# Eight-core hybrid attention block: the forgetting pairs' gates projected in their own unit, the gates' running sums dealt between projections

## The chip, the cores and the metric

The kernel runs as one program on all 8 cores of one Trainium2 chip. Each core computes half of the query blocks of one of the four sequences. The metric is the device time of the slowest core in microseconds (us), lower is better.

## What is computed

One decoder layer with two attention branches side by side, cut here to what matters:

```python
u = rmsnorm(h, pre_norm_g)
(cq, ckv, k_pe_raw, z_mla, fq, fk, fv, f_logit, z_fox, gate_a, gate_b) = split(u @ w_in)
q, kv from rmsnorm(cq) @ w_uq, rmsnorm(ckv) @ w_ukv        # latent branch (MLA), 16 heads
y_mla = (causal_attention(q_m, k_m, v_mla) * silu(z_mla)) @ w_br_mla
log_f = log_sigmoid(f_logit + fox_forget_b)                # forgetting branch (FoX), 16 heads
cum   = cumsum(log_f)                                      # over the positions
y_fox = (causal_attention(fq, fk, fv, logits += cum[t] - cum[s]) * silu(z_fox)) @ w_br_fox
mixed = (sigmoid(gate_a) * y_mla + sigmoid(gate_b) * y_fox) @ w_out
h = h + rmsnorm(mixed, post_norm_g)
```

## The kernel before

**Stages.** A preamble normalises 33 blocks of 128 tokens, transposes them into `uT` and computes the latent projections, to about 165 us. Then 16 **units** follow, alternately a pair of latent heads (`mla` true) and a pair of forgetting heads: latent 0, FoX 0, latent 1, FoX 1 and so on to FoX 7. The branch projections and the output close it, from about 1756 us.

**A unit** consists of 72 **groups** (G0 to G71 in unit 0, G72 on in FoX 0, G216 on in FoX 1). A group is 1,024 score columns in one `ST` buffer of two (L628, TensorE, mostly two matmuls of 512 columns), one exponential of 128x1024 (L803, ScalarE) and, three groups later (`LAG`), the value matmuls of the same columns into `OP` (L645). Groups on the diagonal are masked by GpSimd (L1216). The groups come in 8 sets (query tile M of four, head of two) with 3, 7, 11 or 15 groups for M = 0, 1, 2, 3; unit 0 takes M = 1, 0, 1, 0, 2, 3, 2, 3, the others 2, 1, 2, 1, 0, 3, 0, 3. After the last values of a set VectorE normalises it in four steps (L973, L975, L977, L981, `vector_norm`) and GpSimd multiplies it with the gate (L1249). The first value matmul of a set waits until the set two before it, in the same one of two `OP` buffers, is normalised.

**Filler.** Between the score and value matmuls of each group TensorE works at projections for the heads to come: k, v, q and z (the gate) for token classes c = 0 to 3. k and v of FoX take 33 blocks of 128 tokens with 8 matmuls per output; q and z are 8 matmuls of 512 columns per class (L577 k, L582 v, L586 q, L557 z); the latent ones need fewer matmuls, except z (L563 k, L567 v, L571 q, L557 z). Results go to the two `PJ` banks in turn, and the next user of a bank waits until VectorE has copied it out (L836, two casts of 64x512 for k and q, one for v). A gate goes through a tanh on ScalarE (L745, one buffer `TH`) and a multiply on VectorE (L927). Every engine runs its instructions in the order of one plan.

**The planner** (`attention_plan`): `filler` lists the items of a unit, `columns` prices them (columns of the matmuls plus `COPY_COLS`: 3,300 for k and q, 2,000 for v, 1,640 for z, 2,560 in all for a `cum` step) and `place` hands out, after each group, as much as has fallen due when the whole sum with 8 x 5,600 for the normalisations is spread over 69 of the 72 groups. In a latent unit the items are k and v of the same FoX pair for classes 0 to 2, then q and z for classes 0 to 2. In a FoX unit they are its class 3 (k, v, q, z) and then all classes of the next latent pair, with weight loads between them.

**The running sums** of the forget gates are made once, in unit 0, by 17 `cum` steps that stand together behind latent class 3 and ahead of the FoX projections. Step 0 is an exponential and a logarithm on ScalarE (L796, L798), step 1 a multiply, a scan and a subtraction on VectorE (L1007, L1010, L1013), steps 2 and 3 are float32 matmuls (L655, L656) whose results VectorE copies; behind step 3 VectorE splits the sums into three bf16 parts (L1036 to L1053, `vector_cum_split`). Steps 4 to 16 each transpose up to four blocks (L661), copy them to a buffer `TKS` and store it to DRAM (L1348, SyncE). Two `TKS` buffers take turns, so each copy waits for the store two steps before. After the last store four loads (L1339, L1340) bring the rows of the first pair into `KF` and `QXF`, and GpSimd waits for step 16 before it writes the ones of the last `VF` blocks (L1107).

Of the kernel before, what the change touches and what calls it, by code (L numbers as in the profile page):

```python
# [8 lines left out]
BF16 = mybir.dt.bfloat16  # L9
# [68 lines left out]
CUM_STEPS = 17  # L78
# [45 lines left out]
def of_class(mla, pair, c, kinds):  # L124
    out = []
    for kind in kinds:
        if kind == "k":
            out += [("k", mla, pair, c, t) for t in K_TOK[c]]
        elif kind == "v":
            out += [("v", mla, pair, c, b) for b in V_BLK[c]]  # L130
        else:
            out.append((kind, mla, pair, c, c))
    return out


def attention_plan():
# [71 lines left out]
    def filler(at):  # L208
        mla, pair = UNITS[at]
        items, held = [], []  # L210
        if mla:
            if at == 0:
                items += of_class(True, 0, 3, "kvqz") + [("latent_weights", 1)]
                items += [("cum", k) for k in range(CUM_STEPS)]
            for c in range(3):
                items += of_class(False, pair, c, "kv")
            for c in range(3):
                items += of_class(False, pair, c, "qz")
        else:
            if pair == 7:  # L220
                items.append(("branch_weights", 0))
            items += of_class(False, pair, 3, "kvqz")
            if pair < 7:
                items.append(("weights", pair + 1))
                for c in range(4):
                    items += of_class(True, pair + 1, c, "kvqz")
                if pair < 6:
                    items.append(("latent_weights", pair + 2))
            else:
                items += [("branch_weights", 1), ("branch_weights", 2)]  # L230
                held += [("branch", True, k // 4, k % 4, k) for k in range(EARLY_BRANCH)]
        return items, held

    late = []
    for at, (mla, pair) in enumerate(UNITS):
        plan.append(("unit", (mla, pair)))
        items, held = filler(at)
# [30 lines left out]
def build_program(known):  # L268
# [31 lines left out]
    def sb(name, shape, dt):  # L300
        return es.enter_context(nc.sbuf_tensor(name, list(shape), dt))
# [4 lines left out]
    def view(base, byte_off, shape, dt):  # L306
        esz = 2 if dt == BF16 else 4
        n = int(np.prod(shape[1:]))
        a = base[:, byte_off // 2: byte_off // 2 + n * esz // 2]
        if dt == F32:  # L310
            a = a.bitcast(F32)
        if len(shape) == 3:
            a = a.rearrange("p (a b) -> p a b", a=shape[1])
        return a
# [4 lines left out]
    REGF = sb("REGF", [128, 20928], BF16)  # L319
# [66 lines left out]
    C8, R1 = LFv, INC  # L386
    HI = view(REGF, 30720, [128, 16, NB], BF16)
    MID = view(REGF, 31776, [128, 16, NB], BF16)
    TKS = [view(REGF, 6400 + 1024 * i, [128, 512], BF16) for i in range(2)]

    OGA = view(REGM, 0, [128, 8, NOWN], BF16)
    MT = view(REGM, 32768, [128, 8, NOWN], BF16)
# [12 lines left out]
    PJX = [PJ[0][:, :], PJ[1][:, :], ST[0][:, 1, :], ST[1][:, 1, :]]  # L405
    FB = [(ST[0][:, 0, :], ST[0][:, 1, :]), (ST[1][:, 0, :], ST[1][:, 1, :]), (OP[0][:, :], PJX[0]), (OP[1][:, :], PJX[1])]

    def signal(name):
        return Signal(nc, es, name, known)
# [11 lines left out]
    csn_in = signal("csn_in")  # L421
    kp_saved = [signal("kpe_rows_saved%d" % i) for i in range(2)]
    kpe_in = [signal("kpe_rows_in%d" % i) for i in range(2)]
    tk_saved = [signal("tk_rows_saved%d" % i) for i in range(2)]
    bias_in = signal("bias_rows_in")
    og_saved = [signal("og_rows_saved%d" % i) for i in range(2)]
    oga_in = [signal("oga_in%d" % i) for i in range(2)]
# [14 lines left out]
    te, se, ve, ae, ge = nc.tensor, nc.sync, nc.vector, nc.scalar, nc.gpsimd  # L442
    qt, qs, qv, qa, qg = Queue(te), Queue(se), Queue(ve), Queue(ae), Queue(ge)
# [22 lines left out]
    def cum_matmul_cols(k):  # L466
        return ((0, 495), (495, 33))[k]

    def cum_rows(k):
        if k < 9:  # L470
            return TKsrc, 4 * k, min(4, NB - 4 * k), TKd[0:64, 4 * k * 128:(4 * k + min(4, NB - 4 * k)) * 128]
        g0 = 4 * (k - 9)
        return TQsrc, g0, 4, TKd[64:128, g0 * 128:(g0 + 4) * 128]
# [361 lines left out]
    def vector_copy(out, in_, *event):  # L835
        ve.tensor_copy(out=out, in_=in_).then_inc(*dve_done.up(*event))  # L836
# [81 lines left out]
    def vector_proj(p, sz):  # L918
# [12 lines left out]
        if not p.mla and p.pair == 0:  # L931
            vector_after_sums(p)
# [22 lines left out]
    def vector_after_sums(p):  # L955
        if p.kind in "qz":
            qv.wait_ge(dve_done, "sums")
        if p.c == 3:
            for i in range(2):
                qv.wait_ge(tk_saved[i], "all")  # L960

    def vector_norm(G, sz):
# [41 lines left out]
    def vector_cum(step, u):  # L1004
        if step == 1:
            qv.wait_ge(act_done, "lf")
            ve.scalar_tensor_tensor(out=LFv, in0=LFv, scalar=-1.0, in1=valid_t[:, :].unsqueeze(1).broadcast_to([128, 16, NB]), op0=ALU.mult, op1=ALU.mult).then_inc(*dve_done.up("lfv"))  # L1007
            qv.wait_ge(dve_done, "lfv")
            qv.wait_ge(pool_done, "seg")
            ve.tensor_tensor_scan(out=INC.rearrange("p a b -> p (a b)"), data0=SEG.rearrange("p a b -> p (a b)"), data1=LFv.rearrange("p a b -> p (a b)"),  # L1010
                                  initial=0.0, op0=ALU.mult, op1=ALU.add).then_inc(*dve_done.up("inc"))
            qv.wait_ge(dve_done, "inc")
            ve.tensor_tensor(out=INC, in0=INC, in1=LFv, op=ALU.subtract).then_inc(*dve_done.up("ex"))  # L1013
        elif step in (2, 3):
            u, b = u
            k = step - 2
            c0, cn = cum_matmul_cols(k)
            qv.wait_ge(proj_done, u)
            vector_copy(CUM.rearrange("p a b -> p (a b)")[:, c0:c0 + cn], PJX[b][:, 0:cn], ("cum", u))
            if k == 1:  # L1020
                vector_cum_split(u)
        elif step >= 4:
            u, b = u
            k = step - 4
            src, g0, nb, rows = cum_rows(k)
            qv.wait_ge(proj_done, u)
            if k >= 2:
                qv.wait_ge(tk_saved[k % 2], k - 2)
            vector_copy(TKS[k % 2][0:64, 0:nb * 128], PJX[b].bitcast(BF16)[0:64, 0:nb * 128], ("cum", u))
            dve_done.value["rows", k] = dve_done.count  # L1030
            if step == CUM_STEPS - 1:
                dve_done.value["sums"] = dve_done.count
# [298 lines left out]
    def sync_bias_rows(pair):  # L1331
        if pair:
            qs.wait_ge(scores_done, last_score[False, pair - 1])
        else:
            for i in range(2):
                qs.wait_ge(tk_saved[i], "all")
        for hi in range(2):
            h = 2 * pair + hi
            se.dma_start(out=KF[hi][64:68, :], in_=TKd[4 * h:4 * h + 4, :]).then_inc(*bias_in.up((pair, hi), 16))  # L1339
            se.dma_start(out=QXF[hi][64:68, :], in_=TKd[64 + 4 * h:64 + 4 * h + 4, 0:NOWN]).then_inc(*bias_in.up(pair if hi else (pair, 2), 16))  # L1340

    def sync_attention():
        for what, it in plan:
            if what == "cum" and it[0] >= 4:
                k = it[0] - 4
                src, g0, nb, rows = cum_rows(k)
                qs.wait_ge(dve_done, ("rows", k))
                se.dma_start(out=rows, in_=TKS[k % 2][0:64, 0:nb * 128]).then_inc(*tk_saved[k % 2].up("all" if k >= CUM_STEPS - 6 else k, 16))  # L1348
                if k == CUM_STEPS - 5:
                    sync_bias_rows(0)  # L1350
            elif what == "value" and it.last and it.head == 1:
                key = (it.mla, it.pair, it.M)
                for head in range(2):
                    qs.wait_ge(pool_done, ("og", it.mla, it.pair, head, it.M))
                se.dma_start(out=ogd[0 if it.mla else 1, it.pair, :, it.M * 512:(it.M + 1) * 512], in_=OGS[it.M % 2]).then_inc(*og_saved[it.M % 2].up(key, 16))
                if it.M == 3 and not it.mla and it.pair < 7:
                    sync_bias_rows(it.pair + 1)
                if it.M == 3 and it.pair == 7:
                    sync_outputs_back(0 if it.mla else 1)

    def sync_outputs_back(which):
        qs.wait_ge(values_done, last_score[which == 0, 7])
        for M in (0, 3):
            qs.wait_ge(og_saved[M % 2], (which == 0, 7, M))
        for pair in range(8):
            se.dma_start(out=(OGA, OGB)[which][:, pair, :], in_=ogd[which, pair, :, :]).then_inc(*oga_in[which].up(pair, 16))
# [17 lines left out]
    def sync_program():  # L1384
        sync_preamble()
        sync_attention()
        sync_output()
# [14 lines left out]
def program():  # L1402
    if "nc" not in _CACHE:
        _, es0, values = build_program({})
        nc, es, _ = build_program(values)
        _CACHE["keep"] = (es0, es)
        _CACHE["nc"] = nc
    return _CACHE["nc"]
# [63 lines left out]
```

## Time and profile before

| | before |
|---|---|
| median of 3 runs | 2017.32 us (2015.97 to 2018.75) |
| the profiled execution | 2013.08 us |
| its span (slowest core, core 3) | 2012.0 us; the others 2004.9 to 2011.0 us |
| TensorE busy | 1862.4 us, 93% |
| ScalarE busy | 1339.6 us, 67% |
| VectorE busy | 921.5 us, 46% |
| GpSimd busy | 464.9 us, 23% |

Times in the rows count from the start of the span. A matmul row in the order of time gives start, length and count of a merged stretch; its length has the drain of the last matmul in it, so the work of a stretch is read from start to the next start. What stands in square brackets is the idle time ahead of a row and what ended it.

### The profile page before, as it was taken

To read this page: it belongs to the slowest core of one execution; us is meant where nothing else is said; L and a number is where in the kernel's file an instruction comes from. 1 tells how busy PE (TensorE), PEld (TensorE's weight loads), DVE (VectorE), ACT (ScalarE), POOL (GpSimd) and SP (SyncE) were. 2 spreads that over 40 slices of the span, in tenths; PEclk is the share of its full clock that TensorE was granted. 3 is DMA by queue.
4 is the path that set the end of the run, shared out by engine and by line. 5 is a ranking of instruction groups with operands and counts; after the bars stand their busy time and mean duration, and the time that the engine had idled before them with its cause. 6 is when DMAs were issued, how large, how long until landed. Compare 5 with 4: busy or idle time off the path is not lost.

```text
span 2012.0 us, 34435 instructions; the slowest of 8 cores (2004.9 to 2012.0 us)
## 1 busy us (share of the span) xinstructions
PE 1862.4 (93%) x11239; PEld 948.9 (47%) x11239; DVE 921.5 (46%) x1523; ACT 1339.6 (67%) x1569; POOL 464.9 (23%) x735
## 2 busy tenths in 40 slices
PE   3666999999999999999999999999999999899998
PEld 2443544454445444544554454445444544444443
DVE  5566435543643364446444633564355433222127
ACT  3784677777777777778777877777778776511123
POOL 4674112111211121111111111221121112112432
PEclk9897999999999999999999999999999999999999
DMA  5642001000110010000001000100010013065318
GB/s 157 166 113 38 25 4 30 17 7 6 27 18 6 6 27 18 6 14 19 17 9 25 9 15 9 25 14 12 6 29 9 7 44 83 3 139 104 54 23 292
DMA packets 47085, 82.07 MB, mean 41 GB/s; under 512 B 10816, under 2 KB 24640, under 8 KB 46720
## 3 DMA queue, kind: packets, MB, share of 16 engines
q1 hardware_dynamic: 32016, 56.43, 9.2%
q0 software_dynamic: 14896, 23.43, 7.8%
q8 instruction: 96, 1.57, 0.3%
q14 instruction: 77, 0.63, 0.1%
HBM read 85.17 MB, written 18.11 MB: 51 GB/s over the span
## 4 chain that ended last, share of the span: by engine, by line
PE 78%; DVE 9%; issue 5%; ACT 4%; POOL 2%; DMA 2%; SPq 0%; DVEq 0%; ACTq 0%; POOLq 0%
PE ST L628 20%; PE OP L645 20%; PE PJ L582 6%; PE PJ L577 5%; PE PJ L557 5%; DVE REGM L836 3%; PE PJ L586 3%; PE ST L692 2%; PE OP L690 2%; PE PJ L692 2%; PE ST L690 2%; ACT PTR L803 2%; PE PJ L498 1%; PE ST L707 1%; DVE SM L973 1%
## 5 line engine op out<-in xcount | busy, mean ns | idle before, releaser
L803 ACT ACTIVATE PTR<-ST 128x1024 bf16<-128x1024 f32 x1152 | 1150.4, 1024 | 391.2 <-PE ST L628 372.8
L836 DVE CAST REGF<-PJ 64x512 bf16<-64x512 f32 (+2 forms) x280 | 183.2, 654 | 454.3 <-PE PJ L582 183.8
L645 PE MATMUL OP<-PTR,REGF 128*128 128x512 bf16 (+3 forms) x1344 | 343.7, 348 | 11.4 <-POOL PTR L1216 8.9
L628 PE MATMUL ST<-REGM 128*128 128x512 bf16 (+3 forms) x1344 | 346.0, 351 | 8.5 <-ACT PTR L803 7.6
L628 PE MATMUL ST<-REGF 68*128 68x512 bf16 (+3 forms) x1344 | 344.2, 348 | 3.7 <-ACT PTR L803 0.7
L645 PE MATMUL OP<-PTR,REGM 128*128 128x512 bf16 (+3 forms) x1344 | 344.9, 350 | 2.3 <-DVE SM L981 2.3
L1216 POOL TENSOR_SCALAR_AFFINE_SELECT PTR<-PTR 128x128 bf16<-128x128 bf16 (+1 forms) x256 | 104.1, 407 | 739.8 <-ACT PTR L803 734.7
L645 PEld LDWEIGHTS OP<-PTR,REGF 128*128 128x128 bf16 x1344 | 124.1, 97 | 140.1 <-issue 18.9
L645 PEld LDWEIGHTS OP<-PTR,REGM 128*128 128x128 bf16 x1344 | 125.2, 98 | 130.3 <-issue 11.6
L628 PEld LDWEIGHTS ST<-REGF 68*128 68x128 bf16 x1344 | 118.2, 97 | 129.2 <-issue 35.9
L628 PEld LDWEIGHTS ST<-REGM 128*128 128x128 bf16 x1344 | 115.3, 98 | 126.7 <-issue 48.2
L836 DVE CAST REGM<-PJ 64x512 bf16<-64x512 f32 (+3 forms) x253 | 162.8, 653 | 22.5 <-PE PJ L571 14.0
L582 PEld LDWEIGHTS PJ<-WT,uT 128*128 128x128 bf16 x2112 | 131.1, 98 | 36.5
L582 PE MATMUL PJ<-WT,uT 128*128 128x128 bf16 x2112 | 145.1, 219 | 0.0
L1249 POOL TENSOR_TENSOR SM<-SM,REGM 64x512 bf16<-64x512 f32 x64 | 73.7, 1151 | 279.3 <-DVE SM L981 279.3
L577 PE MATMUL PJ<-uT,WT 128*128 128x512 bf16 (+1 forms) x576 | 136.7, 361 | 0.5 <-DVE REGF L836 0.5
L557 PE MATMUL PJ<-uT,WT 128*128 128x512 bf16 x488 | 128.7, 379 | 8.8 <-DVE REGM L836 8.8
L1249 POOL TENSOR_TENSOR SM<-SM,REGF 64x512 bf16<-64x512 f32 x64 | 73.6, 1151 | 251.9 <-DVE SM L981 222.5
L973 DVE STREAM_TRANSPOSE SM<-OP 64x512 f32<-64x512 f32 x128 | 91.2, 712 | 70.0 <-PE OP L645 67.9
L977 DVE STREAM_TRANSPOSE SM<-R 64x512 f32<-64x512 f32 x128 | 90.3, 706 | 13.5
L981 DVE TENSOR_TENSOR SM<-OP,SM 64x512 f32<-64x512 f32 x128 | 88.1, 688 | 17.8 <-DVE SM L977 11.1
L498 PE MATMUL PJ<-REGF,uT 128*128 128x176 bf16 (+1 forms) x264 | 50.5, 345 | 44.4 <-ACT uT L723 35.9
(168 smaller groups left out, 1628.9 us busy)
## 6 DMA issues: line engine op xcount, KB each, us to landing
REGF<-xl SPq DMA_DIRECT2D x33, 512.0 KB, 3.9
WT<-w_grp POOLq DMA_DIRECT2D x56, 256.0 KB, 6.5
og_rows<-SM SPq DMA_DIRECT2D x64, 128.0 KB, 1.7
REGM<-xl SPq DMA_DIRECT2D x16, 512.0 KB, 5.7
out<-REGF SPq DMA_DIRECT2D x22, 256.0 KB, 3.7
REGM<-og_rows SPq DMA_DIRECT2D x8, 512.0 KB, 9.3
REGF<-og_rows SPq DMA_DIRECT2D x8, 512.0 KB, 16.0
out<-SM SPq DMA_DIRECT2D x10, 256.0 KB, 3.1
```

The lines of the kernel that those rows point to most:

```text
L557: t = te.matmul(out, lhsT=(WZM if p.mla else WF["z"])[:, c, :], rhs=urhs(c, p.i), start=(c == 0), stop=(c == 7))
L577: t = te.matmul(out[:, 0:tn], lhsT=WF["k"][:, c, :], rhs=uT[:, c, t0:t0 + tn], start=(c == 0), stop=(c == 7))
L582: t = te.matmul(out[:, j * 128:(j + 1) * 128], lhsT=uT[:, cc, blk * 128:(blk + 1) * 128], rhs=WF["v"][:, cc, :], start=(cc == 0), stop=(cc ...
L628: t = te.matmul(ST[s][:, bank, at:at + n], lhsT=key_block(G, blk)[0:rows, :], rhs=query_tile(G)[0:rows, G.M * 512 + off:(G.M + 1) * 512], ...
L645: t = te.matmul(OP[G.slot_o][:, off:512], lhsT=value_block(G, blk), rhs=PT[G.n % 4][:, c0:c0 + n], start=(G.first and j == 0), stop=(G.las ...
L803: ae.activation(out=PT[it.n % 4], in_=ST[it.n % 2][:, :, :].rearrange("p a b -> p (a b)"), func=AF.Exp, scale=float(MLA_SCALE if it.mla el ...
L836: ve.tensor_copy(out=out, in_=in_).then_inc(*dve_done.up(*event))
L973: ve.transpose(out=RT[drow, :], in_=OP[G.slot_o][drow, :]).then_inc(*dve_done.up(("rt0",) + key))
L977: ve.transpose(out=RT[drow, :].rearrange("p (b c) -> p b c", c=32), in_=R16[drow, :].unsqueeze(2).broadcast_to([64, 16, 32])).then_inc(*dv ...
L981: ve.tensor_tensor(out=TMP[orow, :], in0=OP[G.slot_o][orow, :], in1=RT[drow, :], op=ALU.mult).then_inc(*dve_done.up(("norm",) + key))
L1216: ge.affine_select(out=p, in_=p, pattern=[[0, len(at)], [1, 128]], compare_op=ALU.is_ge, fill=0.0, base=0, channel_multiplier=-1).then_inc ...
L1249: ge.tensor_tensor(out=OGS[slot][orow, :], in0=TMP[orow, :], in1=(SZM if it.mla else SZF)[orow, tok], op=ALU.mult).then_inc(*pool_done.up( ...
```

## The change

Three things change. In a latent unit the items after k and v are only q of classes 0 to 2; the gates z of the FoX pair for classes 0, 1 and 2 move into the FoX unit of the same pair, z 2 and z 1 ahead of class 3's k, v, q, and z 0 and z 3 behind. In unit 0 the `cum` steps are dealt out: step 0 first of all, step 1 behind latent k, steps 2 and 3 behind latent v, steps 4 to 16 one behind each of the first 13 of the 14 FoX k and v items. The stores have four buffers `TKS` instead of two (the two new ones in the class 3 part of the second `KF` tile), with four semaphores.

```diff
             if at == 0:
-                items += of_class(True, 0, 3, "kvqz") + [("latent_weights", 1)]
-                items += [("cum", k) for k in range(CUM_STEPS)]
+                k, kk, v, vv, q, z = of_class(True, 0, 3, "kvqz")
+                items += [("cum", 0), k, kk, ("cum", 1), v, vv, ("cum", 2), ("cum", 3), q, z, ("latent_weights", 1)]
+            first = [it for c in range(3) for it in of_class(False, pair, c, "kv")]
+            for e, it in enumerate(first):
+                items.append(it)
+                if at == 0 and e < CUM_STEPS - 4:
+                    items.append(("cum", 4 + e))
             for c in range(3):
-                items += of_class(False, pair, c, "kv")
-            for c in range(3):
-                items += of_class(False, pair, c, "qz")
+                items += of_class(False, pair, c, "q")
         else:
             if pair == 7:
                 items.append(("branch_weights", 0))
-            items += of_class(False, pair, 3, "kvqz")
+            items += of_class(False, pair, 2, "z") + of_class(False, pair, 1, "z") + of_class(False, pair, 3, "kvq")
+            items += of_class(False, pair, 0, "z") + of_class(False, pair, 3, "z")
...
-    TKS = [view(REGF, 6400 + 1024 * i, [128, 512], BF16) for i in range(2)]
+    TKS = [view(REGF, at, [128, 512], BF16) for at in (6400, 7424, 14848, 15872)]
...
             qv.wait_ge(proj_done, u)
-            if k >= 2:
-                qv.wait_ge(tk_saved[k % 2], k - 2)
-            vector_copy(TKS[k % 2][0:64, 0:nb * 128], PJX[b].bitcast(BF16)[0:64, 0:nb * 128], ("cum", u))
+            if k >= 4:
+                qv.wait_ge(tk_saved[k % 4], k - 4)
+            vector_copy(TKS[k % 4][0:64, 0:nb * 128], PJX[b].bitcast(BF16)[0:64, 0:nb * 128], ("cum", u))
...
```

The other places follow the four semaphores.

## Rows read from the trace of the kernel before

**Rows 1.** The page: TensorE's busy tenths in 40 equal slices of the span
```profile
PE   3666999999999999999999999999999999899998
```

**Rows 2.** Windows of units: width, busy us of each engine (count), clock, DMA share, GB/s
```profile
165.32:292.58 127.26, 113.56 (x712) 58.51 (x712) 58.50 (x97) 78.53 (x81) 28.16 (x36) 0.92 0.14 26
...
386.44:485.52 99.08, 96.78 (x641) 51.43 (x641) 38.14 (x62) 73.44 (x76) 17.57 (x28) 1.00 0.06 12
485.52:579.39 93.87, 89.80 (x523) 44.15 (x524) 55.23 (x88) 73.59 (x78) 17.87 (x28) 1.00 0.09 18
```

**Rows 3.** TensorE in order of time, unit 0, around the running sums
```profile
183.23 1.01 PE L628 MATMUL ST<-REGM 128*128 128x512 bf16 x2 [2.87 <-ACT PTR L803]
...
185.73 1.99 PE L655 MATMUL PJ<-REGF,tri_f 128*128 128x495 f32 x2 [0.63 <-DVE REGF L1013]
...
198.90 0.60 PE L661 MATMUL PJ<-ident_bf,REGF 128*64 128x128 bf16 x4 [6.11 <-DVE REGF L1053]
...
218.17 0.38 PE L661 MATMUL PJ<-ident_bf,REGF 128*64 128x128 bf16 x4 [1.08 <-DVE REGF L836]
```

**Rows 4.** VectorE in order of time, unit 0
```profile
182.63 0.71 DVE L1007 SCALAR_TENSOR_TENSOR REGF<-REGF,valid_t 128x528 f32<-128x528 f32 x1 [2.20 <-ACT REGF L798]
...
191.46 0.43 DVE L1036 TENSOR_SCALAR REGF<-REGF 128x528 f32<-128x528 f32 x1
...
207.84 0.74 DVE L836 COPY REGF<-PJ 64x512 bf16<-64x512 bf16 x2 [2.67 <-DMA tk_rows<-REGF]
```

**Rows 5.** ScalarE in order of time, unit 0
```profile
167.30 1.94 ACT L803 ACTIVATE PTR<-ST 128x1024 bf16<-128x1024 f32 x2
...
179.52 0.65 ACT L796 ACTIVATE REGF<-FLh 128x528 f32<-128x528 f32 x1
180.24 1.28 ACT L798 ACT_TABLE_LOAD   x1
181.53 0.64 ACT L798 ACTIVATE REGF<-REGF 128x528 f32<-128x528 f32 x1
```

**Rows 6.** Windows of 5 us in unit 0, columns as in rows 2
```profile
165.00:170.00 5.00, 3.65 (x16) 1.66 (x17) 2.99 (x6) 3.65 (x4) 4.40 (x7) 0.61 0.68 89
...
175.00:180.00 5.00, 5.00 (x32) 2.75 (x31) 1.07 (x3) 3.70 (x5) 1.54 (x5) 1.00 0.15 30
...
185.00:190.00 5.00, 4.37 (x7) 1.63 (x7) 3.47 (x6) 0.42 (x1) 2.16 (x3) 0.50 0.39 52
...
200.00:205.00 5.00, 5.00 (x27) 2.03 (x24) 2.80 (x7) 2.07 (x3) 1.44 (x2) 0.63 0.10 26
```

**Rows 7.** TensorE in order of time, unit FoX 1 and the start of latent 2
```profile
515.61 0.60 PE L645 MATMUL OP<-PTR,REGF 128*128 128x512 bf16 x2
516.22 0.59 PE L628 MATMUL ST<-REGF 68*128 68x512 bf16 x2
...
520.14 0.38 PE L567 MATMUL PJ<-WT,REGM 128*128 128x128 bf16 x4 [0.88 <-DVE REGM L836]
...
534.12 0.38 PE L567 MATMUL PJ<-WT,REGM 128*128 128x128 bf16 x4 [0.69 <-DVE REGM L836]
...
545.37 1.02 PE L557 MATMUL PJ<-uT,WT 128*128 128x512 bf16 x4 [1.26 <-DVE REGM L836]
546.23 0.60 PE L628 MATMUL ST<-REGF 68*128 68x512 bf16 x2
...
584.80 0.60 PE L645 MATMUL OP<-PTR,REGF 128*128 128x384 bf16 x4 [1.37 <-POOL PTR L1216]
```

**Rows 8.** VectorE in order of time, unit FoX 1
```profile
513.25 0.69 DVE L927 SCALAR_TENSOR_TENSOR REGF<-SM,PJ 128x512 bf16<-128x512 f32 x1 [3.15 <-ACT SM L745]
...
516.73 0.72 DVE L973 STREAM_TRANSPOSE SM<-OP 64x512 f32<-64x512 f32 x1
...
518.79 0.68 DVE L981 TENSOR_TENSOR SM<-OP,SM 64x512 f32<-64x512 f32 x1 [0.17 <-DVE SM L977]
...
543.83 1.40 DVE L836 CAST REGM<-PJ 64x512 bf16<-64x512 f32 x2
```

More of the change, by code:

```diff
@@ L423, in build_program @@
     kpe_in = [signal("kpe_rows_in%d" % i) for i in range(2)]
-    tk_saved = [signal("tk_rows_saved%d" % i) for i in range(2)]
+    tk_saved = [signal("tk_rows_saved%d" % i) for i in range(4)]
     bias_in = signal("bias_rows_in")
@@ L958, in vector_after_sums @@
         if p.c == 3:
-            for i in range(2):
+            for i in range(4):
                 qv.wait_ge(tk_saved[i], "all")
@@ L1334, in sync_bias_rows @@
         else:
-            for i in range(2):
+            for i in range(4):
                 qs.wait_ge(tk_saved[i], "all")
@@ L1347, in sync_attention @@
                 qs.wait_ge(dve_done, ("rows", k))
-                se.dma_start(out=rows, in_=TKS[k % 2][0:64, 0:nb * 128]).then_inc(*tk_saved[k % 2].up("all" if k >= CUM_STEPS - 6 else k, 16))
+                se.dma_start(out=rows, in_=TKS[k % 4][0:64, 0:nb * 128]).then_inc(*tk_saved[k % 4].up("all" if k >= CUM_STEPS - 8 else k, 16))
                 if k == CUM_STEPS - 5:
```

## The prediction

> **What bounds the kernel now.** The page comes first: from the fifth slice on TensorE's digit stays at 8 or 9 [rows 1]. Then windows by unit show what kind of bound it is. A latent unit lasts 99.1 us with TensorE busy for 96.8, a FoX unit 93.9 with 89.8; ScalarE has 73 to 74 us of work in either, VectorE 38 and 55 [rows 2]. TensorE is the bound and the other engines can only hurt by making it wait. Unit 0 is the exception: 127.3 us with 113.6 busy, at a mean clock of 0.92 [rows 2]. So two questions are put to the order of time: what does TensorE wait for inside a FoX unit, and what in unit 0.
>
> In unit 0 the reader sees single waits around the running sums: 2.87 us for an exponential that stands behind the logarithm, 0.63 for the scan's end, 6.11 for the split, then 1.08 and three smaller ones (0.52, 0.28, 0.52) while the rows go out [rows 3]. Their sum is 12.0 us. Behind the two long ones the clock is at half, 0.50 where it was 1.00 before them, and again a mean of 0.63 behind the split [rows 6]. The order of time has slow matmuls from 183.2 to about 189.5 and from 198.9 to about 203.7, 11.1 us at 1.2 instead of 2.4 GHz, of which half, 5.5, is lost. The sums cost 17.5 us beyond their own work.
>
> In a FoX unit the starts of the stretches leave 6.8 us of gaps in all. Waits for a `PJ` bank are 0.88, 0.69 and 1.26 by the rows (1.05, 0.84 and 1.43 from end of work to next start) and some smaller ones [rows 7]. Others are runs of groups without filler: four matmuls take 0.87 us, less than an exponential's turn (1.94 us for two, so 0.97 each [rows 5]), and a second such group starts 0.17 us late, as at 516.22 [rows 7]. A latent unit leaves 4.4 us, of which 1.4 is a mask that GpSimd brings late at its start [rows 7].
>
> **The gates' move, work.** Three gates are 24 matmuls of 512 columns. Four of them reach from 545.37 to 546.23, 0.215 us each [rows 7], so 5.15 us leave each latent unit and 5.15 us enter each FoX unit: nothing in sum over the 8 pairs. ScalarE's three tanh and VectorE's three multiplies (0.69 each [rows 8]) move along: VectorE in FoX goes from 55 to 57 us in a longer unit. The weight loads of the next pair, issued by GpSimd, come 6 groups later (their use is still over 40 groups off); no mask stands between the new place and the next two groups. The gates are due before the normalised values meet them: z 2 is done in the second group of the unit, the first product with it follows in the fourteenth; z 0 is done in the 20th group, its product in the 42nd. q of class 2 becomes the last item of the latent unit, but it is still due by its 69th group, so three groups cover its copies. All this is priced at nothing; if the last cover were gone it would cost two casts, 1.4 us, per pair.
>
> **The gates' move, waits.** I worked out the new order from the planner's prices. What falls due per group rises in FoX from (153,800 + 44,800) / 69 = 2,878 columns to 3,128, and sinks in latent units from 2,500 to 2,251. Groups without filler fall from 24 to 17 in a FoX unit, and runs of two or more of them from 9 to 3: about 1.1 us of gaps less at 0.17 each. In latent units they go from 25 to 27, with one run of 6 in place of one of 5: 0.2 us more, and one 0.33 us wait for a normalisation less since a v copy instead of a k copy is ahead of it. That is nothing in sum.
>
> Then the `PJ` waits, walked through with the rows' durations: a group is 0.87 us, a gate is copied 1.96 us after its last matmul, a k or the first half of q takes 1.41 us of VectorE, v 0.70, a normalisation 2.7 (516.73 to 519.47) [rows 8]. The waits of now sit where a normalisation is followed by a copy that TensorE is about to need; that is how the cast at 543.83 ends the wait of 545.37. In the new order four places come out late: latent k directly behind z 3, in the next group instead of the second next (1.96 less 1.08, so 0.9); z of latent class 0, three groups behind a normalisation and a q copy (1.2; today it stands clear of one); the first value of a set behind two k copies (0.6); the second half of q of class 1 behind two normalisations (1.35, in place of today's 1.43). The waits of 1.05, 0.84, 0.35, 0.53 and 0.39 go. The walk leaves 5.0 us of gaps instead of 6.8. I allow 0.5 of waits that a walk does not see, about one of the size of today's smaller ones (0.35 to 0.53), and take -1.3 us per FoX unit. Bounds: all `PJ` waits gone with the bare runs, -3.7 - 1.1 = -4.8; today's four larger ones doubled, +3.7 - 1.1 = +2.6. Taken for FoX 0 to 6, the forecast is -9.1 us; FoX 7 has other filler behind its 24th group and is taken at nothing.
>
> **The running sums.** (a) The logarithm. Step 0 now stands behind the very first exponential. Two exponentials ran there in a row from 167.30 [rows 5]; now the second waits for 0.65 + 1.28 + 0.64 us (exponential, table load, logarithm [rows 5]) and ends at about 172.1 instead of 169.2. TensorE needs it for the fourth group's scores and waits from 169.3 on: 2.85 us, just the 2.87 of today. But this stretch is at half clock anyway (0.61 in the first 5 us, 1.00 from 175 on [rows 6]), and the clock rose at about 172.7; a wait at 169 to 172 delays that by some 4 us, 1 us more than what the half clock took there before in work. Start: +3.9. Gone from 180 to 190: 2.87 + 0.63 of waits and 3.1 of half clock, -6.6. The number of table loads doesn't change: the gate of latent class 3 now pays the one that the first gate of FoX paid.
>
> On table loads, ScalarE: Activation LUTs (What ACT_TABLE_LOAD costs) of the Trainium skill puts a switch of sets at 1.283 us of load and as much again of drain. This case's trace has the 1.28 and no such gap, since the load starts 0.08 us behind the end of an activation and ends at the next one's start [rows 5]; by the page the wait at the start would be 1.4 us longer, by the rows it isn't, and I go by the rows.
>
> (b) The split. The split takes VectorE from 191.46 to 198.76, 7.3 us, and still stands in one piece [rows 4]. TensorE no longer runs into it at once: transposes come 10 groups behind step 3. But latent q and z stand between, and z's bank is copied out by VectorE behind the split. Step 3's copy ends at about 180.5 in the new order, the split at 187.8, q's first copies at 189.2; TensorE reaches z (four groups and 0.9 us of q later) at 185.6: 3.6 us of wait. The normalisation of the first set, also queued behind, makes the fifth set's first values wait: 1.4. With up to 2.5 of half clock behind it, as today [rows 6], this is 7.5 us against today's 6.11 + 2.5 = 8.6: -1.1.
>
> (c) The rows. Copies waited for the stores, 2.67 us at a time [rows 4], and TensorE for the copies, 2.4 us in sum [rows 3] with the smaller ones named above. With four buffers and two to four groups between the steps all of it goes: -2.4. GpSimd's ones wait for step 16, which moves from group 25 to group 56; they take 1.5 us, and no value needs them before group 74. The bias rows follow 16 groups ahead of their use, over 20 us; a store took 2 us. Nothing.
>
> Sum for unit 0: 3.9 - 6.6 - 1.1 - 2.4 = -6.2 us. Bounds: all 17.5 gone but a start of 3.5, -14; the split's wait as long as today and a second fall of the clock behind the normalisation, +2.
>
> **Sum.** -6.2 - 9.1 = -15.3 us. The profiled execution: span 2012.0 to 1996.7, with the 1.1 us around it 1997.8. The median of the runs is 0.2% above that execution, so 2017.3 - 15.3 = 2002.0.
>
> **Rivals.**
> 1. Only one part pays. The waits of a FoX unit stay as they are but move, and the sums give 6: 2011; or the split stalls z as long as the transposes before and FoX gives 9: 2008. For it: both walks find old waits replaced by new ones at similar places. Chance 0.2.
> 2. Nothing to be measured (a run can tell 0.2%, 4 us, from no change): 2013 to 2021. Work only changes its unit, TensorE stays at 97%. For it: [rows 2]. Chance 0.18.
> 3. Slower. VectorE's queue in the FoX unit becomes the bound of its light stage. The projections for the next latent pair now have 46 groups instead of 52 and fall due 9% faster per group, with groups close to 1 us and a k item of 1.4 us on VectorE plus a normalisation of 2.7 every set. It decides where k or q copies stand behind a normalisation, and from the point where a unit gains more than 1.1 us of such waits. With today's larger ones doubled it is +2.6 x 7 = +18, less 6 in unit 0: 2029; with half of that 2020. Against it: VectorE is at 59% of a FoX unit now [rows 2]. Chance 0.17.
>
> TensorE: Matmul & The Clock Gate (What's actually happening) of the Trainium skill says that the slow clock is the default and that activity releases it. By that an idle stretch where the clock is low anyway postpones the release; by the rows' own count the price is the 1 us of (a), and if the release came a whole slow stretch (4.8 us, as behind the split) later it would be 2.4, which the range holds.
>
> Chances: forecast 0.45 (1994 to 2007), rivals 0.2, 0.18, 0.17. Faster 0.64, same 0.19, slower 0.17. The range for 8 in 10 is 1991 to 2021: it takes in rivals 1 and 2 and the near part of rival 3, and on the low side half of what the bounds allow.
>
> **What would show it.** Unit 0 from 127.3 to about 116 us (5.2 of it the three gates), with one TensorE wait of about 2.9 at 170, one of 3 to 4 at z of latent class 3 ended by VectorE's casts, none for `tk_rows`. Latent units at 94.0 instead of 99.1, FoX units at about 97.7 instead of 93.9; above 99 the FoX walk is wrong. The wait ahead of latent z (545.37 now) should move to q of class 1. It is all wrong if the last FoX q copies hold up the first scores of FoX units, or if a gate's tanh delays the exponentials that TensorE waits for.

## The result: slower by 0.3%, and the profile after

The changed kernel is slower: the ratio to the kernel before is 1.0032, with a 95% interval of 1.0021 to 1.0043, some 6.5 us. The profiled execution took 2022.18 us against 2013.08. The forecast was 2002, faster, with a chance of 0.64. Both kernels had runs in which the cores of a die ran at a lower clock; the ratio leaves these out, and so do all below.

The page of the changed kernel, with the line that answers to [rows 1], TensorE's busy tenths in 40 slices:

```profile
span 2021.1 us, 34243 instructions; the slowest of 8 cores (2015.8 to 2021.1 us)
...
PE   2667999999999999998999899989999999899998
```

Three slices in the middle, all but the last 5 us of them in FoX units, have fallen from 9 to 8. The windows by unit answer to [rows 2] (width, busy time of TensorE, weight loads, VectorE, ScalarE, GpSimd, then clock, DMA share, GB/s): unit 0, latent 1, FoX 1.

```profile
168.59:283.94 115.35, 104.91 (x676) 55.06 (x687) 59.59 (x94) 75.92 (x77) 28.61 (x36) 0.96 0.15 28
385.12:478.48 93.36, 90.57 (x606) 49.15 (x617) 36.09 (x59) 71.67 (x73) 17.58 (x28) 1.00 0.07 13
478.48:579.38 100.90, 93.61 (x537) 46.60 (x548) 57.31 (x91) 75.21 (x81) 17.84 (x28) 1.00 0.08 17
```

(The trace lacks some matmul records here, so the busy time is a little low; widths are not touched by that.) A unit is measured from the first score of its kind to the first of the next. Added up between the profiled executions:

| stretch | change, us | forecast, us |
|---|---|---|
| unit 0 | 127.26 to 115.35: -11.9 | -11.4 (5.15 of it gates) |
| FoX 0 to 6 | +51.1, 7.3 each (93.9 to 100.9 as a rule) | 3.85 each, +27.0 |
| latent 1 to 7 | -39.7, 5.7 each | 5.15 each, -36.1 |
| FoX 7 | 113.44 to 118.56: +5.1 | +5.15 |
| start of the first score, slowest core | 165.3 to 168.6: +3.3 | 0 |
| branches and output | 256.15 to 257.4: +1.3 | 0 |
| sum | +9.1 | -15.3 |

The first score lies between 161.8 and 167.1 us on the eight cores before and between 162.2 and 168.6 after, with the same median to 0.1, so the 3.3 us say only which core was the slowest. Without them +5.8 is left, which fits the ratio. Unit 0 came out as forecast, the latent units half a microsecond better each, and the loss is in the FoX units: each has 5.15 us of gate work more, and on top of it 1.9 us more of waits, where 1.3 us less was forecast.

TensorE in order of time in FoX 1 of the changed kernel answers to [rows 7]:

```profile
517.11 0.38 PE L567 MATMUL PJ<-REGM,WT 128*128 128x512 bf16 x1 [0.87 <-DVE REGF L931]
...
529.54 0.81 PE L561 MATMUL PJ<-uT,WT 128*128 128x512 bf16 x3 [1.64 <-DVE REGM L840]
...
539.55 0.59 PE L649 MATMUL OP<-PTR,REGF 128*128 128x512 bf16 x2 [0.65 <-DVE SM L985]
...
543.58 0.38 PE L575 MATMUL PJ<-REGM,WT 128*128 128x512 bf16 x1 [1.16 <-DVE REGM L840]
...
569.29 0.38 PE L571 MATMUL PJ<-WT,REGM 128*128 128x128 bf16 x4 [1.92 <-DVE REGM L840]
```

The first four are the four places that the walk named: latent k behind z 3 (L567), latent z of class 0 (L561), the first value of a set (L649), the second half of q of class 1 (L575). The walk had 0.9, 1.2, 0.6 and 1.35, counted from the end of the work to the next start; counted so, these rows give 1.04, 1.81, 0.82 and 1.33. The fifth, v of class 3, it does not name and so has at nothing; it is the largest, 1.92 by the row and 2.09 counted so. VectorE's order shows it, in the place of [rows 8]:

```profile
563.61 1.40 DVE L840 CAST REGM<-PJ 64x512 bf16<-64x512 f32 x2
565.04 0.71 DVE L977 STREAM_TRANSPOSE SM<-OP 64x512 f32<-64x512 f32 x1
...
567.01 0.69 DVE L985 TENSOR_TENSOR SM<-OP,SM 64x512 f32<-64x512 f32 x1
567.74 2.74 DVE L840 CAST REGM<-PJ 64x512 bf16<-64x512 f32 x4
```

The normalisation of a short set (565.04 to 567.70) stands between the copies of two k items. TensorE arrives at the second v item at about 567.2; the bank that it wants still holds the second k item, whose copy starts at 567.74.

### The profile page after: what moved, and what is told of

It reads as the page before. It is cut to its first block, busy times and chain, and to the rows that moved or that the text cites. A ratio compares the mean times of both kernels' runs of the same rounds, so it can differ in the third digit from the quotient of the medians.

```text
span 2021.1 us, 34243 instructions; the slowest of 8 cores (2015.8 to 2021.1 us)
## 1 busy us (share of the span) xinstructions
PE 1844.4 (91%) x11040; PEld 950.9 (47%) x11239; DVE 925.1 (46%) x1523; ACT 1337.8 (66%) x1568; POOL 462.8 (23%) x735
## 4 chain that ended last, share of the span: by engine, by line
PE 75%; DVE 10%; issue 6%; ACT 4%; DMA 3%; POOL 2%; DVEq 0%; SPq 0%; ACTq 0%; POOLq 0%
PE ST L632 20%; PE OP L649 19%; PE PJ L586 6%; PE PJ L581 5%; PE PJ L561 5%; DVE REGM L840 3%; PE PJ L590 3%; PE PJ L696 2%; PE ST L696 2%; PE ST L694 2%; PE OP L694 2%; PE PJ L502 2%; ACT PTR L807 2%; DVE SM L977 2%; DVE SM L981 2%
## 5 line engine op out<-in xcount | busy, mean ns | idle before, releaser
L649 PE MATMUL OP<-PTR,REGF 128*128 128x512 bf16 (+3 forms) x1272 | 328.4, 347 | 17.4 <-POOL PTR L1220 8.7
L632 PE MATMUL ST<-REGM 128*128 128x512 bf16 (+3 forms) x1297 | 335.1, 349 | 10.0 <-ACT PTR L807 5.9
L649 PE MATMUL OP<-PTR,REGM 128*128 128x512 bf16 (+3 forms) x1311 | 337.5, 349 | 4.6 <-POOL PTR L1220 1.5
L649 PEld LDWEIGHTS OP<-PTR,REGF 128*128 128x128 bf16 x1344 | 124.2, 97 | 142.5 <-issue 21.3
L649 PEld LDWEIGHTS OP<-PTR,REGM 128*128 128x128 bf16 x1344 | 125.7, 98 | 129.5 <-issue 9.0
L561 PE MATMUL PJ<-uT,WT 128*128 128x512 bf16 x488 | 127.9, 379 | 15.4 <-DVE REGM L840 15.4
```

Source lines behind the costliest of these rows:

```text
L561: t = te.matmul(out, lhsT=(WZM if p.mla else WF["z"])[:, c, :], rhs=urhs(c, p.i), start=(c == 0), stop=(c == 7))
L632: t = te.matmul(ST[s][:, bank, at:at + n], lhsT=key_block(G, blk)[0:rows, :], rhs=query_tile(G)[0:rows, G.M * 512 + off:(G.M + 1) * 512], ...
L649: t = te.matmul(OP[G.slot_o][:, off:512], lhsT=value_block(G, blk), rhs=PT[G.n % 4][:, c0:c0 + n], start=(G.first and j == 0), stop=(G.las ...
```

## The experiments

Unit lengths are from each profiled execution, medians of latent 1 to 6 and of FoX 1 to 6:

| kernel | ratio to before | interval | unit 0 | latent | FoX |
|---|---|---|---|---|---|
| before | 1 | | 127.3 | 99.1 | 93.9 |
| changed | 1.0032 | 1.0021 to 1.0043 | 115.4 | 93.4 | 100.9 |
| e1 sums only | 1.0014 | 1.0004 to 1.0024 | 129.0 | 99.2 | 93.9 |
| e2 gates only | 1.0118 | 1.0096 to 1.0139 | 125.3 | 93.6 | 101.1 |
| e3 four buffers only | 0.9985 | 0.9976 to 0.9995 | 124.4 | 99.3 | 93.9 |
| e4 changed, short normalisation | 0.9814 | 0.9800 to 0.9828 | 115.6 | 93.3 | 95.0 |
| e5 before, short normalisation | 0.9860 | 0.9844 to 0.9875 | 127.6 | 99.0 | 89.7 |
| e6 changed, gates priced 0 | 0.9925 | 0.9909 to 0.9941 | 114.8 | 93.5 | 97.7 |
| e7 before, gates priced 3,000 | 0.9941 | 0.9928 to 0.9954 | 126.2 | 98.1 | 92.4 |
| e8 e1, weights later | 0.9984 | 0.9975 to 0.9993 | 122.0 | 99.2 | 93.9 |
| e9 e8, dearer gates | 0.9876 | 0.9862 to 0.9890 | 120.6 | 97.7 | 92.1 |
| e10 e8, split in pieces | 0.9960 | 0.9947 to 0.9974 | 117.2 | 99.1 | 94.1 |
| e11 e9, split in pieces | 0.9853 | 0.9837 to 0.9870 | 117.1 | 97.7 | 92.3 |
| e12 e6, weights later, split in pieces | 0.9914 | 0.9900 to 0.9928 | 113.9 | 93.4 | 97.9 |

### The two parts alone: e1, e2, e3

e1 takes the gates' part back, e2 does it alone:

```diff
 # e1, against the changed kernel
-                items += of_class(False, pair, c, "q")
+                items += of_class(False, pair, c, "qz")
...
-            items += of_class(False, pair, 2, "z") + of_class(False, pair, 1, "z") + of_class(False, pair, 3, "kvq")
-            items += of_class(False, pair, 0, "z") + of_class(False, pair, 3, "z")
+            items += of_class(False, pair, 3, "kvqz")
 # e2, against the kernel before: the same lines the other way
```

> The running sums dealt out and the four TKS buffers, with every gate left in the latent unit. My theory: the whole loss of the changed kernel comes from the gates' move, and the sums pay. Unit 0 loses about 6.5 us against the 127.3 of before (to 120 to 122), latent and FoX units stay at 99.1 and 93.9, so the time is 6 to 7 us below that of before (ratio 0.997). Rival: the sums merely push their cost into FoX 0 or behind, then unit 0 is shorter but the ratio is 1.000 (within 0.001).

> The gates' move alone, with the running sums and the two TKS buffers as before. My theory: FoX units go to 100.9 us and latent ones to 93.4, each pair +1.3 to +1.6, FoX 7 and latent 7 together about -0.5; with 7 such pairs the time is 10 to 13 us above before (ratio 1.005 to 1.006). Rival (the sums' dealing does the harm, the gates' move is neutral): ratio 1.000 and FoX units near 99.

The FoX units tell the two apart at once: 93.9 us in e1, 101.1 in e2. The gates' move does that harm and the sums have no part in it. But e1 missed its number: alone, the dealt sums don't pay. Unit 0 takes 129.0 us, not 120 to 122. TensorE's two long waits in it:

```profile
191.66 0.58 PE L560 MATMUL PJ<-uT,WT 128*128 128x512 bf16 x1 [6.36 <-DVE REGM L839]
...
211.26 1.01 PE L648 MATMUL OP<-PTR,REGM 128*128 128x512 bf16 x2 [4.27 <-POOL PTR L1219]
```

The first is latent z behind the split: the wait of 6.11 us for the split is still there, now ahead of z. The second is new, a wait for GpSimd to mask a group. GpSimd in order of time shows why the mask was late:

```profile
205.22 0.62 POOL L1186 DMA_DIRECT2D WT<-w_ukv  x1
205.83 0.55 POOL L1187 DMA_DIRECT2D WT<-w_uq  x1
209.71 0.38 POOL L1194 TENSOR_SCALAR WT<-WT 128x64 bf16<-128x64 bf16 x1 [3.33 <-DMA WT<-w_uq]
210.20 0.60 POOL L1180 DMA_DIRECT2D WT<-w_grp  x1
210.81 1.39 POOL L1219 TENSOR_SCALAR_AFFINE_SELECT PTR<-PTR 128x128 bf16<-128x128 bf16 x3
```

The load of the next pair's latent weights now falls among the short sets, where masks are frequent, and GpSimd stands 3.33 us in the wait for its landing, with three masks queued behind. In the changed kernel TensorE's wait at this place is 1.45 us; its plan of unit 0, with the gates gone, is another. So the parts don't add: the dealing takes 10.0 us off unit 0 with the gates away (125.3 in e2 to 115.4) and adds 1.7 with the gates at home. In e2 the sums in one lump cost more than before, too: TensorE waits 2.75 us for the scan and 8.87 us for the split, where it was 0.63 and 6.11.

```profile
188.53 1.99 PE L656 MATMUL PJ<-REGF,tri_f 128*128 128x495 f32 x2 [2.75 <-DVE REGF L1014]
...
205.07 0.61 PE L662 MATMUL PJ<-ident_bf,REGF 128*64 128x128 bf16 x4 [8.87 <-DVE REGF L1054]
```

e2 is slower by 1.2%, twice the expectation. Its span is 21.7 us above that of before: unit 0 -1.9, FoX 0 to 6 +52.6, latent 1 to 7 -39.1, FoX 7 +5.1, the start +1.0 and 4.0 us behind the last unit. Those 4.0 us lie behind TensorE's work: its last stretch starts 17.7 us later than before, the span ends 21.7 us later. Near the end VectorE waits for a store of the output, which it does not at that place in the kernel before; why the store is late there is left open.

```profile
2027.60 0.69 DVE L1074 TENSOR_TENSOR REGF<-OP,REGM 128x512 f32<-128x512 f32 x1 [2.84 <-DMA out<-REGF]
```

e3 is the kernel before with four `TKS` buffers and the waits that go with them.

> The kernel before with four TKS buffers instead of two and nothing else. Theory: VectorE's waits for the stores go, and with them the 2.4 us for which TensorE waited in unit 0, ratio 0.999. Rival: the copies then wait for the transposes and the time stays, ratio 1.000; the two can't be told apart by the ratio, the waits tell them apart.

Unit 0 takes 2.9 us less and the waits of 0.52, 1.08 and 0.52 us are gone; the ratio agrees. It is the one part of the change that pays by itself.

### VectorE's queue: e4 and e5

In both, three of the four steps of a normalisation are left out in FoX 0 to 6, so these kernels don't compute the reference:

```diff
+        if G.mla or G.pair == 7:
             ve.transpose(out=RT[drow, :], in_=OP[G.slot_o][drow, :])...
             ve.reciprocal(...)
             ve.transpose(out=RT[drow, :]...)...
         ve.tensor_tensor(out=TMP[orow, :], in0=OP[G.slot_o][orow, :], in1=RT[drow, :], op=ALU.mult)...
```

> The changed kernel with three of the four VectorE steps of a normalisation left out in FoX 0 to 6 (the two transposes and the reciprocal; the last multiply stays, on stale factors), so each blocks VectorE 0.7 instead of 2.7 us. Theory: the waits for a PJ bank in the light stage of FoX units (1.8, 1.33, 2.08 us and the 0.8 for a first value) come from normalisations ahead of the copies; they fall to under 1 us together, FoX units go from 100.9 to 95.5 to 97 us. Rival (the copies themselves are too dense for VectorE, or ScalarE's tanh holds the scores up): FoX units stay above 99.

> The kernel before with the same three steps left out in FoX 0 to 6. Theory: its waits of 1.05, 0.84 and 1.43 us in FoX units go as well, FoX units go from 93.9 to about 90.5, and what is left between this kernel and the changed one with the same cut is the 5.15 us of gate matmuls per FoX unit, given back in the latent units: the two times differ by the 6 to 7 us that the sums pay, the changed one being faster. Rival: the gates' move costs its 1.9 us per FoX unit with short normalisations too, and the changed one is slower by 5 us or more.

The windows of a FoX unit, e4 and then e5:

```profile
475.76:570.70 94.94, 93.02 (x536) 46.81 (x547) 45.98 (x70) 75.22 (x81) 17.92 (x28) 1.00 0.09 18
```

```profile
483.09:572.79 89.70, 89.19 (x522) 44.35 (x523) 44.01 (x67) 73.43 (x78) 17.93 (x28) 1.00 0.09 19
```

94.94 less 89.70 is 5.24, the 5.15 us of 24 matmuls and hardly more. Both kernels gained more than expected: 95.0 us for 95.5 to 97, 89.7 for 90.5. With short normalisations the gates' move is neutral in a FoX unit, as the forecast's first term said; the 1.9 us exist only together with the 2.7 us blocks ahead of the copies. The rival, that the move costs in itself, falls: the changed kernel is ahead here by 0.46% of the time before, 9 us where 6 to 7 were expected. ScalarE has its extra tanh and TensorE its extra work in e4 as well, so neither is the cause. But VectorE also has 11 us less to do in these units (45.98 for 57.31 in e4), so that its order counts and not its load takes the next pair of runs.

### The same work at other places: e6 and e7

No item is removed or given another turn in these; one price of the planner is altered, and with it only which group an item falls in.

```diff
 # e6, against the changed kernel
-COPY_COLS = {"k": 3300, "v": 2000, "q": 3300, "z": 1640, "branch": 1640, "cum": 2048}
+COPY_COLS = {"k": 3300, "v": 2000, "q": 3300, "z": 0, "branch": 1640, "cum": 2048}
 # e7, against the kernel before
-COPY_COLS = {"k": 3300, "v": 2000, "q": 3300, "z": 1640, "branch": 1640, "cum": 2048}
+COPY_COLS = {"k": 3300, "v": 2000, "q": 3300, "z": 3000, "branch": 1640, "cum": 2048}
```

> The changed kernel with one number of the planner altered: a gate's copy is priced at 0 instead of 1,640 columns. No work changes; what falls due per group in a FoX unit sinks from 3,128 to 2,937 columns, so the latent projections come slower and stand elsewhere relative to the normalisations. Theory (the loss is where the copies meet the normalisations in VectorE's queue, not the gates themselves): a walk through the new order leaves about 2.7 us less of waits per FoX unit (of 1.8, 0.8, 1.3 and 2.1 us only the last stays), FoX units 98 instead of 100.9, the time some 15 to 19 us below the changed kernel's, ratio to before 0.994 to 0.997. Rival (the gates load the FoX unit with something that a place in the queue doesn't change): ratio stays at 1.003.

> The kernel before, with a gate's copy priced at 3,000 instead of 1,640 columns and nothing else altered. Theory: the kernel before is itself no better placed than by luck. In a FoX unit the waits of 1.05, 0.84 and 1.43 us go and a new one of about 1.3 comes, 2.2 us less per unit; in a latent unit some 1 us less, since the gates are spread over more groups and fewer groups stand without filler. Ratio 0.988 to 0.992. Rival: the planner's prices don't matter at this size, ratio 1.000 (within 0.002).

A latent and a FoX unit of e6, then of e7:

```profile
379.91:473.43 93.52, 91.48 (x618) 49.14 (x617) 36.09 (x59) 71.71 (x73) 17.59 (x28) 1.00 0.06 13
473.43:571.10 97.67, 94.25 (x546) 46.76 (x547) 57.49 (x91) 75.68 (x81) 17.84 (x28) 1.00 0.09 17
```

```profile
389.25:487.38 98.13, 96.49 (x641) 51.48 (x641) 38.15 (x62) 73.46 (x76) 17.50 (x28) 1.00 0.06 12
487.38:579.82 92.44, 89.52 (x523) 44.00 (x524) 55.40 (x88) 73.86 (x78) 17.91 (x29) 1.00 0.09 18
```

The direction held in both, and both missed their range: e6 gained more (0.9925 for 0.994 to 0.997), e7 less (0.9941 for 0.988 to 0.992). The number 1,640 turned to 0 takes 1.1% off the changed kernel, more than the whole change moved it, with VectorE's load unchanged (57.5 against 57.3 us). Its FoX unit takes 97.7 us; that this is also the forecast's number is luck, since the waits are not those of the forecast. The waits for VectorE in FoX 1 add up to 3.3 us in e6 (0.29, 0.65, 0.16, 0.19, 2.02) and to 6.4 in the changed kernel (0.87, 1.64, 0.65, 1.16, 0.19, 1.92), and this difference of 3.1 is nearly the whole 3.2 us between the two units. Only the wait at v of class 3 stays as large:

```profile
561.07 0.38 PE L571 MATMUL PJ<-WT,REGM 128*128 128x128 bf16 x4 [2.02 <-DVE REGM L840]
```

e7 shows that the places of the kernel before can be bettered in the same way, without any of the change. In its FoX units a wait of 0.95 us for a mask comes, which was not foreseen and is a part of what it missed; a wait of 1.10 for VectorE comes too, nearer to the 1.3 that was expected.

```profile
536.29 0.59 PE L645 MATMUL OP<-PTR,REGF 128*128 128x512 bf16 x2 [0.95 <-POOL PTR L1216]
```

A pair, a latent and a FoX unit together, takes 193.0 us before, 194.3 in the changed kernel, 191.2 in e6 and 190.5 in e7 (sums of the table's medians). Moving the gates costs 1.3 us at the planner's old price; altering the price alone, and with it where the copies meet the normalisations, gives 3.1 us back in the changed kernel and 2.5 in the one before.

### Unit 0: e8 and e10

e8 is e1 with the weights' load moved from behind latent class 3 to behind the sixth FoX item.

```diff
-                items += [..., q, z, ("latent_weights", 1)]
+                items += [..., q, z]
...
+                if at == 0 and e == 5:
+                    items.append(("latent_weights", 1))
```

> The running sums dealt out with every gate at home (as in e1_sums_only), and the next pair's latent weights loaded behind the sixth FoX item instead of behind latent class 3. Theory: the 4.3 us for which TensorE waits there for a mask come from GpSimd, which sits in the weight load's wait ahead of it; the wait goes, unit 0 takes 124.5 to 126 instead of 129.0 us, ratio 0.998 to 1.000 instead of 1.0014. Rival (the mask is late since the exponentials are): the wait stays.

The wait for the mask is gone and unit 0 is at 122.0 us. That is 7.0 less than e1, not 4.3, and the clock tells why: in e1 it fell behind that wait (the number third from the right), while in e8 it stays at 1.00 from 195 to 215 us:

```profile
205.00:210.00 5.00, 1.99 (x11) 0.84 (x9) 0.66 (x2) 2.39 (x3) 1.67 (x4) 0.98 0.41 52
210.00:215.00 5.00, 3.74 (x10) 1.40 (x11) 0.49 (x1) 0.00 (x0) 1.81 (x5) 0.50 0.40 56
215.00:220.00 5.00, 4.93 (x34) 2.77 (x34) 3.23 (x7) 3.65 (x4) 0.52 (x1) 0.84 0.05 13
220.00:225.00 5.00, 4.95 (x45) 3.03 (x44) 3.77 (x8) 3.90 (x5) 2.12 (x2) 1.00 0.09 30
```

Half of 5 us and 0.16 of the next 5 are lost, 3.3 us in wall time, of which some 2.7 with TensorE at work. TensorE: Matmul & The Clock Gate (What's actually happening) of the Trainium skill has activity release the slow clock; this trace agrees, 0.50 behind the idle stretch and 1.00 again from 220 us on.

e10 cuts the split, which runs on VectorE for 7.3 us in one block, into six pieces, one per group.

```diff
+            if split and what == "score":
+                next(split[0], None)      # vector_cum_split as a generator, with five yields
```

> As e8_sums_weights_later (sums dealt, gates at home, weights behind the sixth FoX item), and VectorE's split of the sums cut into six pieces of 0.5 to 1.9 us, one per group behind step 3, instead of 7.3 us in one. Theory: the 6.4 us for which TensorE waits at z of latent class 3, and the slow clock behind it, come from that one block ahead of q's copies; the wait falls under 1 us and unit 0 from 122.0 to 114 to 116 us, ratio 0.995 instead of 0.998. Rival (VectorE's work of these groups is the bound however it is cut): unit 0 stays above 119.

Unit 0 falls from 122.0 to 117.2. The wait at z is 2.28 instead of 6.37 us:

```profile
190.71 0.38 PE L562 MATMUL PJ<-uT,WT 128*128 128x512 bf16 x1 [2.28 <-DVE REGM L841]
```

It was to fall under 1, so the pieces still delay q's copies, and two smaller waits (0.92 and 1.28 us) follow; unit 0 was expected at 114 to 116. The block was the cause of most of the wait, not of all.

### Together: e9, e11 and e12

e9 is e8 with a gate priced at 3,000 and `NORM_COLS` at 4,500; e11 is e9 with the split in pieces; e12 is e6 with e8's and e10's edits.

> A version that should beat both: the sums dealt out, gates at home, the latent weights behind the sixth FoX item, a gate's copy priced at 3,000 and a normalisation at 4,500 columns. Theory: the gains of e7 and e8 add, about 24 us in the FoX and latent units and 4 to 6 in unit 0 against before, ratio 0.985 to 0.989. Rival (waits only move): 0.995 or more.

> As e9_sums_dear_gates (0.9876) with the split cut in pieces as in e10. Theory: unit 0 falls by another 5 us or so, ratio 0.984 to 0.986. Rival: 0.987 or more.

> The changed kernel with a gate's copy priced at 0 (as in e6, 0.9925), the latent weights behind the sixth FoX item and the split in pieces. Theory: the 4.2 us wait at z and the 1.3 us wait for a mask in unit 0 go with the slow clock behind the first, 6 to 8 us, ratio 0.989 to 0.990: still above e11, since a pair of units with the gates moved takes 191.2 us at best against 189.8 with the gates at home. Rival (the gates' place is what makes it fast): at or below e11.

A latent and a FoX unit of e9:

```profile
379.73:477.33 97.60, 95.86 (x641) 51.76 (x641) 38.31 (x62) 73.50 (x76) 17.49 (x28) 1.00 0.06 13
477.33:569.56 92.23, 89.51 (x522) 43.97 (x523) 55.34 (x88) 74.12 (x78) 17.91 (x29) 1.00 0.10 18
```

e9 beats both kernels by 1.2% and more, with the gates where they were before and nothing taken from the computation. It alters two prices at once, so what each is worth alone is not shown, beyond e7's 3,000 for a gate. e11 has the lowest ratio, 0.9853, but its interval meets that of e9, so only unit 0 (117.1 against 120.6, where some 5 us less were expected) says that the pieces help there. e12 lies above e11, as expected, at 0.9914 rather than 0.989 to 0.990: the wait at z is gone, and a normalisation that now stands behind pieces of the split makes the next set's values wait 3.20 us.

```profile
193.55 1.01 PE L651 MATMUL OP<-PTR,REGM 128*128 128x512 bf16 x2 [3.20 <-DVE SM L987]
```

Of the versions tried, the best with the gates at home is ahead of the best with them moved by 0.6%. The lower price of a normalisation was tried only with the gates at home, so this is no proof that the other side could not be bettered.

## Why the prediction was wrong, step by step

- **What bounds the kernel** was read rightly: TensorE, and other engines only through its waits.
- **The gates' work**, 5.15 us out of one unit and into the next, was right (e4 against e5: 5.24). In FoX 1 of the changed kernel no wait comes from the three covers that it named (the last q, the weights, the due gates).
- **Latent units**: forecast at nothing beyond the work, measured 0.5 us better each.
- **The waits of a FoX unit** are the step that failed. The forecast had 5.0 us of gaps with an allowance of 0.5 in place of 6.8, so -1.3 us; it is +1.9, 8.7 us of gaps. The term that was missing is the wait at v of latent class 3: the prediction does not name the place and gives no reason for leaving it out. It measured 2.09 us from the end of the work to the next start (1.92 by the row). The prediction's own durations give it when VectorE's backlog is carried on: a normalisation begins at 560.23, and with a gate, a k item, a second normalisation and the copy of the second k item behind it (2.7 + 0.7 + 1.4 + 2.7 + 1.4 = 8.9 us) the bank comes free at 569.1, while TensorE is there at 567.2. The four places that it did name hold, at 4.05 us together where the rows give 5.00; z of class 0 was the most mis-sized, 1.81 for 1.2. Rival 3 named this mechanism and the stage; its cost of +2.6 is nearer to the +1.9 than the forecast's -1.3.
- **The allowance** of 0.5 us was the size of a small wait of the old trace. The wait that it missed was of the size of a block of VectorE's queue (a normalisation takes 2.7 us), not of the size of today's small waits; that block would have been the better bound.
- **Unit 0** was right in sum (-6.8 us beyond the gates, forecast -6.2), and partly by luck, since terms that missed cancel. The split's wait moved to z (4.20, forecast 3.6), as said; the 1.4 us forecast for the values of the fifth set did not come (no wait above 0.20 us for a normalisation stands in the unit). The wait at the start, forecast at 2.85, was 2.09: ScalarE's first table load serves the logarithm too, and with two loads instead of three behind 160 us one is saved, where the prediction said that their number doesn't change. The weights' load was priced at nothing in FoX and not followed in unit 0, where it costs 1.45 us in the changed kernel and 4.27 in e1. And that the sums would pay by themselves holds only once that load is moved: e1 is slower than before, e8 faster.

```profile
174.42 1.01 PE L632 MATMUL ST<-REGM 128*128 128x512 bf16 x2 [2.09 <-ACT PTR L807]
...
192.83 1.55 PE L561 MATMUL PJ<-uT,WT 128*128 128x512 bf16 x5 [4.20 <-DVE REGM L840]
...
208.48 0.60 PE L649 MATMUL OP<-PTR,REGM 128*128 128x384 bf16 x4 [1.45 <-POOL PTR L1220]
```

- **Adding the two parts** was a step of its own. Both alter the same plan, and unit 0 answers with -10 or +1.7 us to the same edit.
- **The range** of 1991 to 2021 ended just short. By the ratio the changed kernel stands at 2017.3 x 1.0032 = 2023.8.

## What to carry to other kernels

Where one engine runs two kinds of work in a fixed order (short copies that free a bank, long blocks that do not), a gain or loss of a per cent can hang on which stands ahead of which, as e6 and e7 show here, and any edit to the plan can alter that. Test an edit at two or three settings of a price that changes nothing but places, before the verdict on the edit itself. When walking through a queue, carry its backlog through every item to the end of the stage, and put the longest block of that queue, not today's smallest wait, as the bound of what was overlooked. Where an engine's queue holds a wait for a load to land, look at what stands behind it: in e1 it was three masks, and TensorE waited 4.27 us.

## What the hardware showed that I had not expected

A wait of the same length can let the clock fall or not. Each of FoX 0 to 6 of the changed kernel has the 1.92 us wait at v of class 3. FoX 3 takes 102.67 us and not 100.9: in it the clock fell behind that wait, in the other six, with windows at 1.00, it did not.

```profile
950.00:955.00 5.00, 4.78 (x25) 2.10 (x24) 4.52 (x8) 4.94 (x7) 1.56 (x2) 1.00 0.02 3
955.00:960.00 5.00, 3.08 (x17) 1.51 (x16) 4.17 (x7) 2.16 (x3) 1.15 (x1) 0.82 0.08 26
960.00:965.00 5.00, 5.00 (x21) 2.05 (x20) 2.76 (x4) 3.42 (x4) 0.00 (x0) 0.84 0.00 0
```

(0.18 + 0.16) x 5 us is 1.7 us, nearly the whole difference. The same wait stands in every FoX unit from 0 to 6 of e2, e6 and e12 too, at 1.9 to 2.4 us, and the clock fell behind it once, twice and twice: with the changed kernel in 6 of 28 cases. The two in e6 make FoX 0 and FoX 2 take 99.3 and 99.4 us where its other units take 97.7 or 98.1; in FoX 0:

```profile
365.00:370.00 5.00, 2.98 (x17) 1.51 (x16) 4.25 (x7) 2.02 (x3) 1.15 (x1) 0.82 0.08 26
370.00:375.00 5.00, 5.00 (x21) 2.10 (x20) 2.51 (x4) 3.52 (x4) 0.00 (x0) 0.84 0.00 0
```

A wait of this length so costs nearly twice itself now and then; what decides in which unit is left open.
